# Moving the score normalisation, part of the top-k rounds, a column copy and the gate sum in a four-layer transformer kernel

## What was changed

In the mixer of the first kind: four of the 16 rounds on 256 columns move from slot 29 to slot 25; the copy of the turned gate columns (`bm_col`) moves from slot 20 to slot 21, behind the rounds of slot 20, and the first `value` slot on TensorE (22) still waits for it; the four multiplications that scale the mLSTM output `num` move from GpSimd, where they came after its last weight slot, to VectorE, right behind the reciprocal in step `p == 1` of the attention loop. In `merge2` the gated second half and the sum are no longer written over the PSUM bank but to SBUF (`m.tmp`, `m.y`), the bank is given back after the gating, and the last two operations read `m.y`.

```diff
@@ -869,8 +869,8 @@
         iitems = [(tb, h) for tb in ranked for h in range(HEADS)]
         IDX0 = MV0 + 1
         index_at = {IDX0 + i: range(3 * i, 3 * i + 3) for i in range(8)}
-        rounds_at = {14: 3, 15: 2, 16: 2, 17: 2, 18: 2, 19: 2, 20: 2, 21: 3, 22: 3, 23: 5, 24: 5, 25: 1,
-                     26: 3, 27: 3, 28: 3, 29: 7}
+        rounds_at = {14: 3, 15: 2, 16: 2, 17: 2, 18: 2, 19: 2, 20: 2, 21: 3, 22: 3, 23: 5, 24: 5, 25: 5,
+                     26: 3, 27: 3, 28: 3, 29: 3}
         ROUNDS = TOPK // 8
         mitems = [(h, sb) for h in range(MH) for sb in range(NT)]
         blocks = [3, 2, 1, 0]
@@ -922,11 +922,6 @@
                         pool.affine_select(out=w_, in_=w_, compare_op=ALU.is_ge, fill=0.0, base=0,
                                            pattern=[[1, P]], channel_multiplier=-1).then_inc(masked, 1)
                 s.rests(pool, t0 + t + 2, t0 + t + 3)
-            pool.wait_ge(minv_ready, 1)
-            for tb in range(NT):
-                pool.tensor_tensor(num[:, tb, :, 0:MD], num[:, tb, :, 0:MD],
-                                   mden[:, MH * tb:MH * tb + MH].unsqueeze(2).to_broadcast([P, MH, MD]), ALU.mult)\
-                    .then_inc(mscaled, 1)
 
         def tensor(pe):
             uses = [0] * 8
@@ -1310,8 +1305,8 @@
         def vector(dve):
             step = Signal(dve, order)
             S = lambda sem: Signal(dve, sem)
-            sums, args, wready, iused, soft, asc, late, early = (S(x) for x in (
-                gate_sums, arg_ready, weight_ready, irelu_used, soft_in, ascaled, late_ready, early_ready))
+            sums, args, wready, iused, soft, asc, msc, late, early = (S(x) for x in (
+                gate_sums, arg_ready, weight_ready, irelu_used, soft_in, ascaled, mscaled, late_ready, early_ready))
 
             def rope(r):
                 bank, dst = ropes[r]
@@ -1368,6 +1363,10 @@
                         step(dve.tensor_tensor(cql[:, k, :], cqf[:, k, :], cqh[:, k, :].bitcast(F32),
                                                ALU.subtract))
                     dve.sem_inc(latent_ready, 1)
+                if t == V0 - 1:
+                    dve.wait_ge(rows_turned, 1)
+                    dve.tensor_copy(bm_col, ps[4][:, 0:32]).then_inc(cols_ready, 1)
+                    dve.wait_ge(cols_ready, 1)
                 for r in rope_at.get(t, ()):
                     rope(r)
                 if t == 5:
@@ -1395,10 +1394,6 @@
                     wcol = wi_col[:, 8 * tb + h:8 * tb + h + 1]
                     iused(dve.scalar_tensor_tensor(acc_, m.sq[:, n % 2, 0:(tb + 1) * P], wcol,
                                                    causal(tb) if h == 0 else acc_, ALU.mult, ALU.add))
-                if t == V0 - 2:
-                    dve.wait_ge(rows_turned, 1)
-                    dve.tensor_copy(bm_col, ps[4][:, 0:32]).then_inc(cols_ready, 1)
-                    dve.wait_ge(cols_ready, 1)
                 bank = ps[t % 4]
                 if kind == "conv":
                     dve.wait_ge(conv_base, c + 1)
@@ -1482,7 +1477,10 @@
                     dve.tensor_tensor(msum, msum, mden, ALU.add).then_inc(mroot_in, 1)
                 if p == 1:
                     dve.wait_ge(mroot, 1)
-                    dve.reciprocal(mden, msum).then_inc(minv_ready, 1)
+                    step(dve.reciprocal(mden, msum))
+                    for tb in range(NT):
+                        msc(dve.tensor_tensor(num[:, tb, :, 0:MD], num[:, tb, :, 0:MD],
+                                              md3[:, tb, :].unsqueeze(2).to_broadcast([P, MH, MD]), ALU.mult))
                 if MEND <= p < MEND + MH:
                     h = p - MEND
                     if h >= 2:
@@ -2282,7 +2280,7 @@
             def parts(*ks):
                 for k in ks:
                     act.wait_ge(sum_ready, k + 1)
-                    act.activation(m.hh[:, k, :], ps[k % 4][:], ACT.Copy, scale=0.5).then_inc(head_written, 1)
+                    act.activation(m.hh[:, k, :], m.y[:, k, :], ACT.Copy, scale=0.5).then_inc(head_written, 1)
 
             for t in range(PROJ):
                 if t > PROJ // 2:
@@ -2298,23 +2296,21 @@
 
             def rest(k):
                 dve.wait_ge(head_written, k + 1)
-                dve.scalar_tensor_tensor(m.hl[:, k, :], ps[k % 4][:], 0.5, m.hh[:, k, :].bitcast(F32),
+                dve.scalar_tensor_tensor(m.hl[:, k, :], m.y[:, k, :], 0.5, m.hh[:, k, :].bitcast(F32),
                                          ALU.mult, ALU.subtract).then_inc(h_ready, 1)
-                dve.wait_ge(h_ready, k + 1)
-                dve.sem_inc(bank_free, 1)
-
-            for n in range(KD):
+
+            for n in range(2 * KD):
                 s.done(dve, t0 + n // 2)
-                dve.scalar_tensor_tensor(m.y[:, n, :], gm[:, n, :], 1.0, ps[n % 4][:], ALU.add, ALU.mult)\
+                dst = m.y[:, n, :] if n < KD else m.tmp[:, 0, :]
+                dve.scalar_tensor_tensor(dst, gm[:, n, :], 1.0, ps[n % 4][:], ALU.add, ALU.mult)\
                    .then_inc(bank_free, 1)
-            dve.wait_ge(bank_free, KD)
-            for k in range(KD):
-                bank = ps[k % 4][:]
-                s.done(dve, t0 + (KD + k) // 2)
-                step(dve.scalar_tensor_tensor(bank, gm[:, KD + k, :], 1.0, bank, ALU.add, ALU.mult))
-                dve.tensor_tensor(bank, m.y[:, k, :], bank, ALU.add).then_inc(sum_ready, 1)
-                if k:
-                    rest(k - 1)
+                if n >= KD:
+                    dve.wait_ge(bank_free, n + 1)
+                    dve.tensor_tensor(m.y[:, n - KD, :], m.y[:, n - KD, :], m.tmp[:, 0, :], ALU.add)\
+                       .then_inc(sum_ready, 1)
+                    dve.wait_ge(sum_ready, n - KD + 1)
+                if n > KD:
+                    rest(n - KD - 1)
             rest(KD - 1)
         return Stage(sync, gpsimd, tensor, scalar, vector)
```

More of the change, by code:

```diff
@@ L836, in build @@
         "iscore", "irelu", "irelu_used", "peak_row", "mscore", "arg_ready", "decay", "weight_ready", "masked",
-        "mout", "mout_copied", "msums", "mroot_in", "mroot", "minv_ready", "mscaled", "mturned", "gated_ready", "mhead",
+        "mout", "mout_copied", "msums", "mroot_in", "mroot", "mscaled", "mturned", "gated_ready", "mhead",
         "early_ready", "score", "soft_in", "weights", "turned", "copied_even", "copied_odd", "pv", "out_copied",
@@ L851, in first_mixer @@
          iscore, irelu, irelu_used, peak_row, mscore, arg_ready, decay, weight_ready, masked,
-         mout, mout_copied, msums, mroot_in, mroot, minv_ready, mscaled, mturned, gated_ready, mhead,
+         mout, mout_copied, msums, mroot_in, mroot, mscaled, mturned, gated_ready, mhead,
          early_ready, score, soft_in, weights, turned, copied_even, copied_odd, pv, out_copied,
```

## The program it belongs to

```python
# first kind
idx_score = jnp.einsum('ths,th->ts', jax.nn.relu(idx_logits), wib)
idx_score = jnp.where(key_pos[None, :] <= t[:, None], idx_score, -jnp.inf)
_, sel = lax.top_k(idx_score, n_sel)                 # n_sel = 128
...
h = num / jnp.maximum(jnp.abs(den), jnp.exp(-m_row))[..., None]
...
hm = rms_norm(hm, mlstm_out_norm.reshape(MLSTM_HEADS, MLSTM_HEAD_DIM))
hm = (jax.nn.sigmoid(o_m).reshape(b_, seq, MLSTM_HEADS, MLSTM_HEAD_DIM) * hm).reshape(b_, seq, MLSTM_WIDTH)
return jnp.concatenate([att, hm], axis=-1) @ w_out
# second kind
g_a, g_b = jnp.split(jax.nn.sigmoid(g_merge), 2, axis=-1)
y = g_a * (o_nsa @ w_proj_nsa) + g_b * (o_sb @ w_proj_sb)
return y @ w_out
```

## The kernel as it stood

| | |
|---|---|
| median of 3 executions | 3140.61 us (3131.92 to 3140.72) |
| the profiled execution, its own time | 3140.72 us |
| its span in the trace | 3139.0 us |
| TensorE busy | 3038.9 us (97%) |
| VectorE busy | 1677.1 us (53%) |
| GpSimd busy | 1394.7 us (44%) |
| ScalarE busy | 1235.8 us (39%) |
| mean granted TensorE clock | 0.972 |
| chain of waits that ended last | TensorE 91%, VectorE 5%, ScalarE 1%, issue 1%, DMA 1% |

### Its profile

How to read it: one execution, slowest core, us unless ns; L and a number is a source line. 1 busy time by engine, 2 the same in 40 slices (tenths; PEclk the granted TensorE clock), 3 DMA queues, 4 the chain that set the end, 5 groups by cost and what they waited for, 6 DMA issues and landing times.

```text
span 3139.0 us, 40030 instructions
## 1 busy us (share of the span) xinstructions
PE 3038.9 (97%) x14910; PEld 2422.7 (77%) x14910; DVE 1677.1 (53%) x2917; ACT 1235.8 (39%) x2444; POOL 1394.7 (44%) x1196
## 2 busy tenths in 40 slices
PE   6999899999999999999999999999999999999998
PEld 5677778888776788888867687888887677888886
DVE  7787656623677553223385746554245656565521
ACT  3345432233345432233354534434334545343432
POOL 2331255545432254445542545444464335454443
PEclk9998899998999899999999999999999999999999
DMA  5422346632421122322331122232232211223222
GB/s 219 126 86 100 122 169 245 243 105 77 125 81 41 41 84 95 100 93 89 119 101 41 54 81 81 94 101 96 96 110 90 81 48 61 94 81 101 94 93 75
DMA packets 92977, 316.54 MB, mean 101 GB/s; under 512 B 12016, under 2 KB 12656, under 8 KB 92656
## 3 DMA queue, kind: packets, MB, share of 16 engines
q1 hardware_dynamic: 92784, 313.99, 30.1%
HBM read 301.36 MB, written 2.10 MB: 97 GB/s over the span
## 4 chain that ended last, share of the span: by engine, by line
PE 91%; DVE 5%; ACT 1%; issue 1%; DMA 1%; POOL 0%; SPq 0%; DVEq 0%; ACTq 0%
PE bank L199 24%; PE bank L200 23%; PE bank L201 23%; PE bank L1831 2%; PE bank L1852 2%; PE bank L1885 2%; PE bank L418 1%; PE bank L419 1%; DVE sel L1351 1%; PE bank L422 1%; PE bank L534 1%; PE bank L1118 1%; PE bank L958 1%; DVE small L1350 1%; PE bank L432 1%
## 5 line engine op out<-in xcount | busy, mean ns | idle before, releaser
L182 POOL TENSOR_TENSOR wl<-raw,wh 128x512 fp32r<-128x512 f32 (+1 forms) x952 | 1241.0, 1308 | 1571.8 <-ACT wh L171 1571.1
L171 ACT ACTIVATE wh<-raw 128x512 fp32r<-128x512 f32 (+1 forms) x952 | 587.7, 623 | 1369.9 <-PE bank L201 1273.2
L199 PE MATMUL bank<-hh,wh 128*128 128x512 f32 x2368 | 945.6, 399 | 0.8 <-DVE hl L1516 0.4
L200 PE MATMUL bank<-hl,wh 128*128 128x512 f32 x2368 | 925.2, 391 | 0.0
L201 PE MATMUL bank<-hh,wl 128*128 128x512 f32 x2368 | 924.9, 391 | 0.0
L199 PEld LDWEIGHTS bank<-hh,wh 128*128 128x128 f32 x2368 | 446.0, 188 | 128.7 <-issue 34.6
L201 PEld LDWEIGHTS bank<-hh,wl 128*128 128x128 f32 x2368 | 446.0, 188 | 95.5
L200 PEld LDWEIGHTS bank<-hl,wh 128*128 128x128 f32 x2368 | 446.3, 188 | 89.2 <-issue 0.5
L201 PE MATMUL bank<-hidh,wl 128*128 128x512 f32 x704 | 273.9, 389 | 0.0
L199 PE MATMUL bank<-hidh,wh 128*128 128x512 f32 x704 | 273.9, 389 | 0.0
L200 PE MATMUL bank<-hidl,wh 128*128 128x512 f32 x704 | 273.9, 389 | 0.0
(11 more groups left out here) (395 smaller groups left out, 4159.9 us busy)
## 6 DMA issues: line engine op xcount, KB each, us to landing
raw<-in_w SPq DMA_DIRECT2D x444, 512.0 KB, 3.4
mod_raw2a<-in_wmod SPq DMA_DIRECT2D x28, 512.0 KB, 4.6
mod_raw2b<-in_wmod SPq DMA_DIRECT2D x28, 512.0 KB, 4.8
mod_raw<-in_wmod SPq DMA_DIRECT2D x24, 512.0 KB, 4.2
raw<-in_w SPq DMA_DIRECT2D x32, 384.0 KB, 3.0
first_mods<-in_wmod SPq DMA_DIRECT2D x16, 512.0 KB, 13.8
tmp<-rawb SPq DMA_DIRECT2D x72, 64.0 KB, 2.4
turn<-sine SPq DMA_DIRECT2D x56, 64.0 KB, 2.0
```

The lines of the kernel that those rows point to most:

```text
L171: act.activation(self.m.wh[:, t % 2, w_], self.m.raw[:, t % RING, w_], ACT.Copy)\
L182: pool.tensor_tensor(self.m.wl[:, t % 2, w_], self.m.raw[:, t % RING, w_], self.m.wh[:, t % 2, w_].bitcast(F32), ALU.subtract)\
L199: pe.matmul(out, wh, xh, start=start, stop=False)
L200: pe.matmul(out, wh, xl, start=False, stop=False)
```

## Timing with the edit

The kernel now needs 0.65% more time.

| | before | after |
|---|---|---|
| median | 3140.61 us (3131.92 to 3143.36, 5 executions) | 3161.77 us (3154.82 to 3164.4, 5 executions) |
| ratio | | 1.0065, 95% interval 1.0051 to 1.0081 |
| profiled execution | 3140.72 us, span 3139.0 us | span 3163.5 us |
| TensorE busy | 3038.9 us | 3051.1 us |
| mean granted TensorE clock | 0.972 | 0.968 |

The change made the kernel slower by 0.65%, some 20 us. The prediction was 3148 us, and the result lies outside its range.

A forecast was written before the change was run, and what follows sets the result against it. The prediction took TensorE to bound the kernel, but VectorE just ahead of the output-gate slots. It summed 3140.6 + 6 (rounds and copy) + 0 (scaling) + 1.6 (merge) to 3148 us, range 3139 to 3156 us.

The forecast's parts named there:

- The moved rounds: Ahead of the output-gate slots: four rounds in VectorE's chain bring mLSTM weights 3.9 us later per layer, nothing back at slot 29.
- The copy: Before slot 22: a new TensorE stall of 4.0 us that only uses up slack and can give 1 us back per layer.
- The scaling: In the attention loop: four multiplications take 2.8 us on VectorE against 5.01 on GpSimd but delay maximum and copy; counted 0.
- The merge: At the merge's end: sum of two SBUF tiles 1.32 us against 0.69 us from PSUM, about 0.8 us per layer.
- The clock: At the output-gate slots: the later stall and half-clock matmuls behind it may be spared, 1 us back per layer.

## Review

### Why the prediction was wrong

The main cause of the measured loss (20 us, 0.65%) is two kinds of new stall of TensorE, each in two layers, and a lower clock beside them. One stands ahead of the first `value` slot, where TensorE waits 3.9 us for the copy of the gate columns that now lies behind two top-k rounds on VectorE; with the copy and the rounds moved and nothing else the kernel lost 0.29% (0.10 to 0.47), some 9 us. The other stands at the end of the merge, where TensorE waits 2.7 us (0.2 us before) for the last-but-one rest (`hl`, what is left of a block of the output product's input beside its rounded part); with the merge changed alone it lost 0.31% (0.18 to 0.44), some 10 us. The scaling on VectorE cost 0.18% (0.02 to 0.33), some 6 us. The three add up to 25 us, within their intervals the measured 20 us.

Work and clock are told apart here by the product of time and mean granted clock over all recorded executions, which moves less from one execution to the next than the time does. The whole change raised it by 12.7 us: 6.2 us for rounds and copy, 1.3 us for the scaling, 3.9 us for the merge, each of the three changed by itself. The other 7 to 8 us of the loss came with a lower mean clock. The prediction had 6, 0 and 1.6 us for the three, and no loss for the clock. So two of its steps failed: the merge, which was sized at less than half, and the clock, whose fall was left out.

- **The moved rounds: the delay was right, its price alone was not.** The prediction put the four rounds into an unbroken chain on VectorE and the weights 3.9 us later. With the rounds alone moved TensorE's wait grew from 1.46 to 5.39 us, as forecast, and nothing came back at the old place. But the kernel then lost 0.55% (0.35 to 0.75), about 17 us where two waits longer by 3.9 us give 8: its six recorded executions ran at a mean clock of 0.9685 instead of 0.9723. The product of time and clock rose by only 4.9 us, less than the waits; where the difference came back was not settled.
- **The copy: right in mechanism.** The prediction said that TensorE would stop for 4.0 us before slot 22, that this uses slack in front of the same VectorE chain, and that it saves the later wait. The trace after shows 3.86 us, and no wait for the weights at the first output-gate slot. Both delays together lost some 9 us, where they lost 17 us and 14 us alone, so they overlap as forecast. The forecast of 6 us for the pair lies inside the measured 3 to 15 us; the product of time and clock gives 6.2 us. That the figures agree so well is in part luck: the 1 us per layer counted back rests on the wait of 1.46 us, and other profiles of the same code show that wait in one layer or in none, and without it TensorE takes 70.9 us instead of 72.4 us from the first `value` slot to the attention loop. With the copy alone moved it took 70.1 us, so between 0.8 and 2.3 us come back.
- **The scaling: forecast 0, a small loss was missed.** The four multiplications took 2.87 us on VectorE as forecast, against 4.0 to 5.0 us on GpSimd. But two maxima and a copy stand behind them there. In the second layer TensorE reaches the third step's transposes only at 1007.47 us, after a wait of 3.87 us for the exponentials, and the scaled output at 1009.20 us, 14.1 us after the last mLSTM products began; before the change it was 12.0 us. The prediction had seen that delay and set it off in full against the shorter scaling. With the scaling alone moved the loss is only just outside the noise, and the product of time and clock gives 1.3 us of it.
- **The merge: this step failed.** The prediction allowed 0.8 us per layer; the stretch around the merge grew by 4.0 and 3.9 us. It priced the last sum at 1.32 us, from another addition of two SBUF tiles; it took 1.73 us. It had no term for the last-but-one rest, 0.68 us in the kernel before; its first operand moved from PSUM to SBUF too, and it took 1.64 us. Together they are the greater part of the 2.5 us by which TensorE's wait grew. And the prediction left out the restart of TensorE at half clock behind the wait, with matmuls 0.43 us apart instead of 0.23 us for some 3 us, about 1.5 us more. With the same order of operations but the gated half and the sum in PSUM, sum and rest took 0.69 to 0.70 us beside the same work on GpSimd, the wait fell to 0.4 us and the time was 1.0012 of the kernel before (0.9999 to 1.0026). So it is the two SBUF inputs that cost, and the new order at most 0.2 us of wait per layer.
- **The clock: left out but for 1 us back.** The prediction counted only one half-clock stretch that might vanish. Over the recorded executions the mean clock fell from 0.9723 to 0.9700 with the whole change, and that is worth the 7 to 8 us that the stalls themselves don't explain. In the profiled execution the second attention loop shows it most: 8.7 us longer, with its granted clock down to 0.71 over the 70 us from 998 us on, where the kernel before had 0.84 over the 65 us from 995 us on. This loop takes 66 to 76 us in the profiles of eight kernels. With the merge changed alone, whose code lies behind this loop, it took 71.9 us with 38 us at the lower level, where the kernel before has 65.9 us with 20 us. So a single profile can't tell which part of the change lowers the clock. What starts the longer low stretches was not settled.

The slowdown of the two operations agrees with the Trainium skill, SBUF — State Buffer, section "Who interferes with whom": a VectorE instruction with two SBUF inputs contends with a GpSimd instruction that reads SBUF, and one with at most one SBUF input, outside the 2-port modes, does not. The trace of the kernel after has the sum at 1.73 us when it starts 0.09 us behind GpSimd's split and at 0.69 us with GpSimd idle, and the trace with one PSUM operand has it at 0.70 us beside the split.

### What to carry to other kernels

An operand moved from PSUM to SBUF can change the price of every later operation that reads it with a second SBUF operand: look in the timeline for what GpSimd does at that moment, and price each of them by its slowest row, above all at the tail that TensorE waits for. A one-line producer, such as a 0.19 us copy, belongs ahead of long work in its engine's program order if another engine waits for it. And two delays that run into the same chain don't add, while every new TensorE stall can cost clock on top: time the parts together as well as alone.

### What the runs showed of the hardware

At the two new stalls, waits of 2.7 to 3.9 us, TensorE's matmuls then ran 0.43 us apart instead of 0.23 us for about 3 us after the merge (granted clock 0.50 from 2731 to 2734 us) and for about 3 to 6 us after the stall at slot 22 (0.50 from 196 to 199 us; the 0.23 us returned at 201.6 us in the kernel after and at 198.8 us with the copy alone moved). In some places the slow spacing began with the first matmul behind the wait, in others four or so ran 0.23 us apart first. The time of one and the same kernel moved with its mean granted clock: over 22 executions of the kernel after, 0.966 went with 3167 us and 0.973 with 3154 to 3155 us, about 2 us for 0.001 of clock. GpSimd was slowed too by the shared work: its two splits at the end of the merge took 2.95 us with VectorE's sum and rest of two SBUF inputs beside them, and 2.53 us in the kernel before.
